# Gated delta rule: blocked elimination of matrix and right-hand side in one pass in place of a formed inverse

## The diff under test

At each level the kernel now multiplies the masked block once with two things side by side, the remaining matrix W and the right-hand side R (256 columns per head instead of 128), and subtracts the product from both. No inverse is kept; after seven levels R is the solution, and the product of inverse and right-hand side, its copy by ScalarE and the masks for the kept part are gone. The last level works on R alone and contracts 64 rows. State, queries and keys lie in one tile, so that each head's keys as the stationary side meet all three in one matmul of 384 columns. The factors of the keys' norms are put on other operands: the beta and norm factors are joined into one and go into the decay matrix. The steps stay 24.

```diff
-        B = [place(f"gdn{i}", [P, GH, P]) for i in range(14)]
+        sqk = place("state_q_k", [P, 3, HEADS, P])
+        state, q_in, k_in = (sqk[:, i] for i in range(3))
+        v_in, kd, pt, rows_d = (place(name, [P, GH, P]) for name in ("v_in", "kd", "pt", "rows_d"))
+        wr = place("w_r", [P, 2, GH, P])
+        W, R = wr[:, 0], wr[:, 1]
+        qo, ko = place("qo", [P, GH, P]), place("ko", [P, GH, P])
...
+        c_k, root_k = small[:, 40:44], small[:, 44:48]
...
+        def k_product(what):
+
+            return PS[:, 2:2 + GH, P * what:P * (what + 1)]
+
+        def level_bank(i, what):
+
+            return PS[:, 4 + i // 2, 2 * P * (i % 2) + P * what:2 * P * (i % 2) + P * (what + 1)]
+
+        def level_banks(what, width=P):
+
+            return PS[:, 4:6, :].rearrange("p b (i w c) -> p (b i) w c", i=2, w=2)[:, :, what, 0:width]
+
+        KS, KQ, KK = range(3)
...
-            for masks, first, row in ((levels, 0, 1), (keep, 1, 0)):
-
-                const(pool.memset(masks[:], 0.0))
-                for l in range(LEVELS):
-                    s = 1 << l
-                    n = P // (2 * s)
-                    m = masks[:, l, :].rearrange("p (n w) -> p n w", w=2 * s)
-                    const(pool.memset(m[:, :, s * first:s * (first + 1)], 1.0))
-                    const(pool.affine_select(out=m, in_=m, compare_op=ALU.is_ge, fill=0.0, base=-s * row,
-                                             pattern=[[-2 * s, n], [0, 2 * s]], channel_multiplier=1))
-                    const(pool.affine_select(out=m, in_=m, compare_op=ALU.is_ge, fill=0.0, base=s * (row + 1) - 1,
-                                             pattern=[[2 * s, n], [0, 2 * s]], channel_multiplier=-1))
-            const(pool.tensor_copy(m_masks[:, 0:META_LEVELS, :], keep[:, 0:META_LEVELS, :]))
-            const(pool.tensor_scalar(keep[:], keep[:], -1.0, 1.0, ALU.mult, ALU.add))
-            const(pool.tensor_tensor(strict[:], upper[:], ident[:], ALU.subtract))
+            const(pool.memset(levels[:], 0.0))
+            for l in range(LEVELS):
+                w = 1 << l
+                n = P // (2 * w)
+                m = levels[:, l, :].rearrange("p (n w) -> p n w", w=2 * w)
+                const(pool.memset(m[:, :, w:2 * w], 1.0))
+                const(pool.affine_select(out=m, in_=m, compare_op=ALU.is_ge, fill=0.0, base=0,
+                                         pattern=[[-2 * w, n], [0, 2 * w]], channel_multiplier=1))
+                const(pool.affine_select(out=m, in_=m, compare_op=ALU.is_ge, fill=0.0, base=w - 1,
+                                         pattern=[[2 * w, n], [0, 2 * w]], channel_multiplier=-1))
...
-                pool.wait_ge(S["norms_ready"], v + 1)
+                pool.wait_ge(S["k_factors"], 4 * v + 3)
                 pool.wait_ge(S["decay_exp"], v + 1)
-                pool.tensor_tensor(B[9][:], B[9][:], heads_of(norm_r[:, GH:]), ALU.mult).then_inc(S["decay_ready"], 1)
-                pool.wait_ge(S["beta_k_ready"], v + 1)
-                pool.wait_ge(S["nt_ready"], v + 1)
-
-                def level_mask(l):
-
-                    if l >= 2:
-                        pool.wait_ge(S["x_ready"], LEVELS * v + l - 1)
-                    pool.tensor_tensor(mask_buf[l % 2][:], over_heads(levels[:, l, :]), heads_of(beta_k), ALU.mult) \
-                        .then_inc(S["mask_ready"], 1)
-
-                pool.tensor_tensor(B[11][:], B[10][:], over_heads(strict[:]), ALU.mult).then_inc(S["z_masked"], 1)
-                level_mask(0)
-                level_mask(1)
-                pool.wait_ge(S["n_turned"], v + 1)
-                for l in range(LEVELS):
-                    pool.wait_ge(S["z_ready"], (LEVELS + 1) * v + l + 1)
-                    pool.tensor_tensor(kept[:], B[11][:], over_heads(keep[:, l, :]), ALU.mult).then_inc(S["z_kept"], 1)
-                    if l + 2 < LEVELS:
-                        level_mask(l + 2)
-                    if l == 3 and following is not None:
-                        stage(*following)
+                pool.tensor_tensor(rows_d[:], rows_d[:], heads_of(c_k), ALU.mult).then_inc(S["decay_ready"], 1)
+                if following is not None:
+                    stage(*following)
...
-                act.wait_ge(S["vn_product"], v + 1)
-                act.activation(B[10][:], bank(3), ACT.Copy).then_inc(S["vn_ready"], 1)
-                yield
...
+                dve.wait_ge(S["norms_ready"], v + 1)
+                dve.tensor_tensor(beta_k, bh, norm_r[:, GH:], ALU.mult).then_inc(S["k_factors"], 1)
+                dve.tensor_tensor(root_k, norm_e[:, GH:], norm_r[:, GH:], ALU.mult).then_inc(S["k_factors"], 1)
+                dve.wait_ge(S["k_factors"], 4 * v + 1)
+                dve.tensor_tensor(c_k, beta_k, norm_r[:, GH:], ALU.mult).then_inc(S["k_factors"], 1)
+                dve.tensor_scalar(nbeg, heads_half(hf, D_BEGIN), -1.0, None, ALU.mult).then_inc(S["nbeg_ready"], 1)
+                dve.wait_ge(S["k_factors"], 4 * v + 3)
+                dve.tensor_tensor(ged_k, heads_half(hf, D_END), c_k, ALU.mult).then_inc(S["k_factors"], 1)
                 dve.wait_ge(S["qkv_turned"], 3 * v + 3)
-                dve.tensor_tensor(B[6][:], bank(2), heads_of(bh), ALU.mult).then_inc(S["vb_ready"], 1)
-
-                dve.wait_ge(S["norms_ready"], v + 1)
-                dve.tensor_tensor(beta_k, bh, norm_r[:, GH:], ALU.mult).then_inc(S["beta_k_ready"], 1)
-                dve.tensor_tensor(ged_k, heads_half(hf, D_END), norm_r[:, GH:], ALU.mult).then_inc(S["kd_factor"], 1)
-                dve.wait_ge(S["beta_k_ready"], v + 1)
-                dve.scalar_tensor_tensor(nbeg, beta_k, -1.0, heads_half(hf, D_BEGIN), ALU.mult, ALU.mult) \
-                    .then_inc(S["nbeg_ready"], 1)
-                dve.wait_ge(S["kd_factor"], v + 1)
-                dve.tensor_tensor(B[5][:], bank(1), heads_of(ged_k), ALU.mult).then_inc(S["kd_ready"], 1)
-                yield
-                dve.wait_ge(S["kk_done"], v + 1)
+                dve.tensor_tensor(v_in[:], bank(1), heads_of(root_k), ALU.mult).then_inc(S["vb_ready"], 1)
+                dve.wait_ge(S["k_factors"], 4 * v + 4)
+                dve.tensor_tensor(kd[:], bank(0), heads_of(ged_k), ALU.mult).then_inc(S["kd_ready"], 1)
+                yield
+                dve.wait_ge(S["k_products"], v + 1)
                 dve.wait_ge(S["decay_ready"], v + 1)
-                dve.tensor_tensor(B[10][:], bank(3), B[9][:], ALU.mult).then_inc(S["nt_ready"], 1)
-                dve.wait_ge(S["kq_done"], v + 1)
-                dve.tensor_tensor(B[4][:], bank(4), B[9][:], ALU.mult).then_inc(S["pt_ready"], 1)
-                yield
-                dve.wait_ge(S["s_products"], 2 * v + 1)
+                dve.tensor_tensor(nt[:], k_product(KK), rows_d[:], ALU.mult).then_inc(S["nt_ready"], 1)
+                dve.tensor_tensor(pt[:], k_product(KQ), rows_d[:], ALU.mult).then_inc(S["pt_ready"], 1)
+                yield
+                yield
+
+                dve.wait_ge(S["nt_ready"], v + 1)
+                dve.tensor_tensor(X[:], nt[:], over_heads(levels[:, 0, :]), ALU.mult).then_inc(S["x_ready"], 1)
+                dve.wait_ge(S["vb_ready"], v + 1)
                 dve.wait_ge(S["nbeg_ready"], v + 1)
                 for b in range(GH):
-                    dve.scalar_tensor_tensor(B[0][:, b, :], bank(5)[:, b, :], nbeg[:, b:b + 1],
-                                             B[6][:, b, :], ALU.mult, ALU.add).then_inc(S["rhs_ready"], 1)
-                yield
-
-                dve.wait_ge(S["z_masked"], v + 1)
-                dve.tensor_tensor(B[11][:], B[11][:], over_heads(ident[:]), ALU.add).then_inc(S["z_ready"], 1)
+                    dve.scalar_tensor_tensor(R[:, b, :], k_product(KS)[:, b, :], nbeg[:, b:b + 1], v_in[:, b, :],
+                                             ALU.mult, ALU.add).then_inc(S["rhs_ready"], 1)
                 dve.wait_ge(S["n_turned"], v + 1)
-                dve.wait_ge(S["mask_ready"], LEVELS * v + 1)
-                dve.tensor_tensor(XB[0][:], bank(2), mask_buf[0][:], ALU.mult).then_inc(S["x_ready"], 1)
+                dve.tensor_copy(W[:], bank(1)).then_inc(S["w_ready"], 1)
                 yield
                 for l in range(LEVELS):
-                    dve.wait_ge(S["z_kept"], LEVELS * v + l + 1)
-                    dve.wait_ge(S["z_product"], LEVELS * v + l + 1)
-                    dve.tensor_tensor(B[11][:], kept[:], bank(1), ALU.subtract).then_inc(S["z_ready"], 1)
+                    dve.wait_ge(S["level_product"], LEVELS * v + l + 1)
+                    if l < LEVELS - 1:
+                        left = P - (2 << l)
+                        dve.wait_ge(S["w_ready"], LEVELS * v + l + 1)
+                        dve.tensor_tensor(W[:, :, 0:left], W[:, :, 0:left], level_banks(0, left), ALU.subtract) \
+                            .then_inc(S["w_ready"], 1)
+                    dve.wait_ge(*((S["r_ready"], LEVELS * v + l) if l > 0 else (S["rhs_ready"], GH * v + GH)))
```

(138 more changed lines are left out.)

13 lines of the change are left out of this document (4 added, 9 removed).

## The program it belongs to

```python
def gated_delta_rule_chunked(q, k, v, beta, g):
    """Chunked gated delta rule, S_t = a_t S_{t-1} (I - b_t k_t k_t^T) + b_t k_t v_t^T, o_t = S_t^T q_t.
    q, k: (B, T, H, DK) l2-normalised; v: (B, T, H, DV); beta, g (log decay): (B, T, H). T % CHUNK == 0. float32.
    """
    B, T, H, DK = q.shape
    DV = v.shape[-1]
    N = T // CHUNK

    def to_chunks(a):
        return a.reshape(B, N, CHUNK, H, a.shape[-1]).transpose(0, 1, 3, 2, 4)

    qc = to_chunks(q * (DK ** -0.5))
    kc = to_chunks(k)
    vc = to_chunks(v)
    bc = beta.reshape(B, N, CHUNK, H).transpose(0, 1, 3, 2)
    gc = jnp.cumsum(g.reshape(B, N, CHUNK, H).transpose(0, 1, 3, 2), axis=-1)

    incl = jnp.tril(jnp.ones((CHUNK, CHUNK), dtype=bool))
    strict = jnp.tril(jnp.ones((CHUNK, CHUNK), dtype=bool), k=-1)
    diff = gc[..., :, None] - gc[..., None, :]
    decay = jnp.exp(jnp.where(incl, diff, -jnp.inf))

    kb = kc * bc[..., None]
    a_mat = jnp.where(strict, jnp.einsum('bnhid,bnhjd->bnhij', kb, kc) * decay, 0.0)
    eye = jnp.broadcast_to(jnp.eye(CHUNK, dtype=jnp.float32), a_mat.shape)
    t_mat = lax.linalg.triangular_solve(a_mat, eye, left_side=True, lower=True, unit_diagonal=True)
    u = jnp.einsum('bnhij,bnhjd->bnhid', t_mat, vc * bc[..., None])
    w = jnp.einsum('bnhij,bnhjd->bnhid', t_mat, kb * jnp.exp(gc)[..., None])
    qk = jnp.einsum('bnhid,bnhjd->bnhij', qc, kc) * decay
    q_dec = qc * jnp.exp(gc)[..., None]
    k_dec = kc * jnp.exp(gc[..., -1:] - gc)[..., None]
    g_last = jnp.exp(gc[..., -1])

    def step(state, inp):
        u_n, w_n, qk_n, qd_n, kd_n, gl_n = inp
        v_new = u_n - jnp.einsum('bhcd,bhde->bhce', w_n, state)
        o_n = jnp.einsum('bhcd,bhde->bhce', qd_n, state) + jnp.einsum('bhij,bhje->bhie', qk_n, v_new)
        state = state * gl_n[..., None, None] + jnp.einsum('bhcd,bhce->bhde', kd_n, v_new)
        return state, o_n

    xs = tuple(jnp.moveaxis(a, 1, 0) for a in (u, w, qk, q_dec, k_dec, g_last))
    s0 = jnp.zeros((B, H, DK, DV), jnp.float32)
    _, o = lax.scan(step, s0, xs)
    return o.transpose(1, 0, 3, 2, 4).reshape(B, T, H, DV)
...
    qkv = jax.nn.silu(causal_dwconv(jnp.concatenate([q, k, v], axis=-1), conv_w)).astype(jnp.float32)
    q, k, v = jnp.split(qkv, [QK_DIM, 2 * QK_DIM], axis=-1)
    q = l2_norm(q.reshape(B, L, N_HEADS_A, HEAD_DIM_K))
    k = l2_norm(k.reshape(B, L, N_HEADS_A, HEAD_DIM_K))
    v = v.reshape(B, L, N_HEADS_A, HEAD_DIM_V)
    beta = jax.nn.sigmoid(b_logit.astype(jnp.float32))
    g = -jnp.exp(a_log.astype(jnp.float32)) * jax.nn.softplus(
        a_logit.astype(jnp.float32) + dt_bias.astype(jnp.float32))
    pad = (-N_META) % CHUNK
    padt = lambda a: jnp.pad(a, ((0, 0), (pad, 0)) + ((0, 0),) * (a.ndim - 2))
    o = gated_delta_rule_chunked(padt(q), padt(k), padt(v), padt(beta), padt(g))[:, pad:]
    zf = z.astype(jnp.float32).reshape(B, L, N_HEADS_A, HEAD_DIM_V)
    o = o * lax.rsqrt(jnp.mean(o * o, axis=-1, keepdims=True) + RMS_EPS) * o_norm_w.astype(jnp.float32) * jax.nn.silu(zf)
    y_a = o.reshape(B, L, V_DIM).astype(dt) @ w_proj_a
    ...
    merged = jax.nn.sigmoid(gate_a) * y_a + jax.nn.sigmoid(gate_b) * y_b
```

## Where the time went without the edit

| what | value |
|---|---|
| time, median of 3 | 2660.43 us (2660.03 to 2661.71) |
| the profiled execution | 2660.74 us, its span 2658.8 us |
| TensorE busy | 2612.6 us (98%) |
| VectorE busy | 1812.4 us (68%) |
| ScalarE busy | 999.5 us (38%) |
| GpSimd busy | 336.7 us (13%) |
| share of TensorE in the chain that ended last | 91% |
| 400 to 600 us: TensorE, VectorE, ScalarE, GpSimd busy | 200.00, 107.64, 52.69, 89.58 us |
| 400 to 600 us: granted TensorE clock, DMA share | 1.00, 0.32 |

### One profiled run, no edit

One profiled execution on the slowest core, in us unless ns is written; L12 is line 12 of the kernel. 1 busy time (PEld: TensorE's weight loads), 2 busy tenths in 40 slices (PEclk: granted clock), 3 DMA queues, 4 the chain that ended last, 5 costly groups with the idle time before them and its releaser, 6 DMA issues.

```text
span 2658.8 us, 43837 instructions
## 1 busy us (share of the span) xinstructions
PE 2612.6 (98%) x17358; PEld 2382.7 (90%) x17358; DVE 1812.4 (68%) x1715; ACT 999.5 (38%) x1016; POOL 336.7 (13%) x342
## 2 busy tenths in 40 slices
PE   8999999999999999999989999999999999999998
PEld 7999988888889977888879999999999998888886
DVE  4444555555553234558888888888888888888898
ACT  4443322222222232223354444444444444333334
POOL 5000034444442500110000000000000000000000
PEclk9999999999999999999999999999999999999999
DMA  4333323233333334779343444544454449866462
GB/s 140 100 90 93 86 82 93 83 91 85 88 91 95 107 91 153 242 264 329 128 148 124 154 157 148 178 151 156 148 181 150 154 150 344 275 198 219 162 203 102
DMA packets 346856, 400.86 MB, mean 151 GB/s; under 512 B 11625, under 2 KB 300562, under 8 KB 345618
## 3 DMA queue, kind: packets, MB, share of 16 engines
q1 hardware_dynamic: 287122, 335.39, 40.1%
q10 hardware_dynamic: 59664, 64.51, 7.1%
HBM read 328.02 MB, written 71.84 MB: 150 GB/s over the span
## 4 chain that ended last, share of the span: by engine, by line
PE 91%; DVE 3%; issue 2%; DMA 2%; ACT 1%; POOL 1%; SPq 0%; DVEq 0%; ACTq 0%; POOLq 0%
PE psum L2102 34%; PE psum L2420 10%; PE psum L2421 10%; PE psum L2422 10%; PE psum L2395 6%; PE psum L2397 6%; PE psum L2396 6%; PE psum L2256 2%; DMA dn_raw<-in_w_ffn_down 1%; PE psum L2262 1%; PE psum L2051 1%; PE psum L2079 1%; DMA w_raw<-in_w_proj_a 1%; PE psum L2335 1%; PE psum L2240 0%
## 5 line engine op out<-in xcount | busy, mean ns | idle before, releaser
L2102 PE MATMUL psum<-hn_hi,w_hi 128*128 128x264 f32 (+1 forms) x1600 | 450.6, 330 | 0.0
L2102 PE MATMUL psum<-hn_lo,w_hi 128*128 128x264 f32 (+1 forms) x1600 | 449.4, 330 | 0.0
L2102 PE MATMUL psum<-hn_hi,w_lo 128*128 128x264 f32 (+1 forms) x1600 | 448.6, 329 | 0.0
L1370 DVE TENSOR_TENSOR w_lo<-w_raw,w_hi 128x1024 fp32r<-128x1024 f32 x144 | 189.4, 1317 | 259.3 <-ACT w_hi L926 258.9
L926 ACT ACTIVATE w_hi<-w_raw 128x1024 fp32r<-128x1024 f32 x144 | 152.2, 1058 | 415.7 <-PE psum L2102 389.1
L2102 PEld LDWEIGHTS psum<-hn_hi,w_lo 128*128 128x128 f32 x1600 | 268.5, 188 | 22.8
L2102 PEld LDWEIGHTS psum<-hn_lo,w_hi 128*128 128x128 f32 x1600 | 268.8, 188 | 22.4 <-issue 0.7
L2102 PEld LDWEIGHTS psum<-hn_hi,w_hi 128*128 128x128 f32 x1600 | 268.8, 188 | 22.2 <-issue 0.2
L2395 PE MATMUL psum<-dn_hi,act_hl 128*128 128x512 f32 x616 | 240.9, 391 | 2.7 <-DVE dn_lo L1689 1.8
L2396 PE MATMUL psum<-dn_lo,act_hl 128*128 128x512 f32 x616 | 240.3, 390 | 0.0
L2397 PE MATMUL psum<-dn_hi,act_hl 128*128 128x512 f32 x616 | 240.2, 390 | 0.0
(11 more groups left out here) (353 smaller groups left out, 6276.0 us busy)
## 6 DMA issues: line engine op xcount, KB each, us to landing
w_raw<-in_w_in SPq DMA_DIRECT2D x144, 512.0 KB, 3.9
ffn_raw<-in_w_ffn_gate SPq DMA_DIRECT2D x44, 1024.0 KB, 7.1
ffn_raw<-in_w_ffn_up SPq DMA_DIRECT2D x44, 1024.0 KB, 6.5
dn_raw<-in_w_ffn_down SPq DMA_DIRECT2D x32, 1024.0 KB, 8.2
act_hl<-act_dram SPq DMA_DIRECT2D x56, 512.0 KB, 9.1
act_dram<-comb_hi ACTq DMA_DIRECT2D x22, 896.0 KB, 4.2
act_dram<-comb_lo ACTq DMA_DIRECT2D x22, 896.0 KB, 6.2
out_raw<-in_w_out SPq DMA_DIRECT2D x16, 1024.0 KB, 9.9
```

The costliest lines, as they stand in the source:

```text
L1370: dve.tensor_tensor(wlo[s][:], raw[s][:], whi[s][:].bitcast(F32), ALU.subtract).then_inc(S["lo_ready"], 1)
L2102: ins = pe.matmul(o, lhs, r, start=kt == 0 and i == 0, stop=kt == 4 * n_chunks - 1 and i == 2)
```

## Expected

TensorE time in the delta rule's stage was taken as the bound: +5.1, -0.9 and -0.1 us per half chunk, net +4.1, over eight halves +33 us, plus 3 us of waiting, gave 2696 us, between 2687 and 2708.

## On the chip

The edit cost 1.4% of the run time.

| | before | after |
|---|---|---|
| time, median of 4 | 2660.52 us (2660.03 to 2661.71) | 2696.61 us (2696.17 to 2697.42) |
| ratio, 95% interval | | 1.0135 [1.0123, 1.0147] |
| span of the profiled execution | 2658.8 us | 2694.8 us |
| TensorE, VectorE, GpSimd busy | 2612.6, 1812.4, 336.7 us | 2648.6, 1815.5, 160.8 us |

The kernel became 36.1 us slower. TensorE is busy 36.0 us longer, and the span is 36.0 us longer. GpSimd lost over half of its work, and nothing came of it.

A forecast was written before the change was run, and what follows sets the result against it.

The forecast's parts named there:

- six level groups per half with twice the columns, 8 halves: Delta rule levels: doubling the streamed columns costs 6 x 8 x 107 ns = +5.1 us per half chunk.
- the product of inverse and right-hand side dropped: Delta rule stage: one multiplication no longer needed, -0.9 us per half chunk.
- state, queries and keys behind one stationary side: Products with the keys: as many columns streamed as before, in fewer loads that were hidden already; no time change.
- halved shapes of the last level: Seventh level: product stays at 128 columns; the halved transposition ahead of it saves some 0.1 us per half chunk.
- TensorE waiting for the other engines: Ahead of level 0: VectorE's longer chain through the key factors may make TensorE wait, 3 us altogether.
- TensorE bounds the stage: Delta rule stage: TensorE waits only 2.6 us there, so VectorE, ScalarE and GpSimd work removed or moved is hidden.
- The price of a column: Float32 matmul records on TensorE: streaming sets their time, 429 ns per 512 columns, 107 ns per 128.
- weight loads are hidden: TensorE matmuls in the delta rule: streaming, not loading, holds the engine, so fewer loads save nothing.
- The rival: Level matmuls: loads hold short records, so 256 columns cost like 128; saves 21 us, 2639 us; faster given 0.03.
- the main term: Delta rule levels: twice the streamed columns in six groups per half chunk, +5.1 us each half.

## Looking back

### Why the prediction held in its sum, and which of its steps did not

The cause is TensorE's streamed columns. Before the change each of six doubling levels streamed 128 float32 columns per head; after it, 256. With the right-hand side left out of these products, and all of VectorE's work kept, the kernel took 2657.19 us instead of 2696.61: 39 us, where the change as a whole cost 36.1 us (2660.52 to 2696.61 us). From the other side, the kernel before with the level product run twice took 2713.73 us, 53 us more than its 2660.85. Some 43 us of these are the columns (48 groups of 2.02 instead of 1.12 us) and 10 us a cost of its own, told in the last section.

Each step of the prediction, with what the traces give (us; a group of matmuls is priced from its start to the start of the second gate matmul behind it):

| step | forecast | measured |
|---|---|---|
| six level groups per half with twice the columns, 8 halves | +41 | +40 (48 x 0.84) |
| the product of inverse and right-hand side dropped | -7 | -7 (8 x 0.89, its price in the trace before) |
| state, queries and keys behind one stationary side | 0 | -0.9 (8 x -0.11) |
| halved shapes of the last level | -0.8 | +3.4 to +3.8 |
| TensorE waiting for the other engines | +3 | about +1 |
| sum | +36 | +36 to +37 by the rows, +36.1 by the times |

The rows other than the first add up to between -3 and -4 us, and the kernel with the right-hand side left out of the level products, in which only these rows differ from the kernel before, was 3.7 us faster than it (2657.19 beside 2660.85 us).

**That TensorE bounds the stage: held.** Its waits in the stage were 2.6 us before and 3.4 us after, and the stage from its first to its last transposition grew from 495.6 to 531.7 us, by the whole of the difference. GpSimd's busy time fell from 336.7 to 160.8 us, and no gain is seen: TensorE waited for it in neither kernel.

**The price of a column: held.** It was read from records of 128 and 512 columns (101 and 429 ns from start to start) and taken as 107 ns per 128 columns. Eight records (four matmuls) of 256 columns then should occupy TensorE 0.86 us longer than eight of 128; the starts show 1.96 instead of 1.12 us.

**That weight loads are hidden: held.** The rival was that the load holds a record of 128 columns, so that one of 256 costs no more and three groups fewer per half make the kernel faster, 2639 us. With the two sides of the levels and the three of the keys in matmuls of their own, 512 more loads, the kernel took 2699.78 us, 3.2 us more. A load shows 190 ns in the profile, and 6 ns of it reach the path. The Trainium skill, "TensorE: Matmul & The Clock Gate", section "Step-by-step: what each phase is for", says that a load is pulled ahead of matmuls in flight when the row groups do not conflict or the load goes to the background buffer; by that, the loads should hardly be seen, and the trace agrees.

**That one stationary side for the keys changes nothing: off by a little.** Before, the three products with the keys and the one of queries and state made two blocks of 2.02 us each, and the transposition behind them took 0.67 us. Afterwards a block of 384 columns takes 2.81 us, and transposition and query product together 417.01 - 415.45 = 1.56 us. Less a gate matmul of 0.23 us in each, that is 4.02 against 3.91 us: 0.1 us per half saved, 0.9 us in all, where the forecast had nothing.

**That the halved shapes of the last level save 0.1 us per half: this step failed, and in sign.** The prediction took the 64-column transposition for cheaper and gave the product that contracts 64 rows no cost of its own. That product took 1.42 us where a full one takes 1.12. The matmuls just ahead of it and of the 64-column transposition lasted 0.09 us longer each. Together it is 0.48 us per half. With both put back to full size the kernel took 2693.17 us instead of 2696.61. The cost lies at the borders: the first weight load of the halved product started only with its own matmul (387.93 and 387.94 us), and so did the load behind it (389.02 us), where the full product's first load started 0.24 us ahead. The Trainium skill, "TensorEngine Tiling (Array Packing)", section "Key Properties", says that changing the tiling mode drains TensorE; by that rule each halved shape among full ones must pay at its entry and its exit, and the trace agrees: 0.32 instead of 0.23 us between starts ahead of it, and 389.02 - 387.94 = 1.08 instead of 0.81 us from its start to the next gate matmul. That a drain is the reason is not shown by a run of its own: none has halved shapes without the switch.

**That TensorE waits 3 us for VectorE ahead of the first level: failed too.** It never waits for VectorE in the changed stage. VectorE's second update took 680 ns in each of 48 groups and stood in nobody's way. There is one wait of 3.4 us, in the first half, for ScalarE's square of the queries: the joined product of the keys needs it one step earlier than the product with the state did before. TensorE's granted clock behind the wait was 0.70 in 3.4 us and 0.66 in the next 2 us, a mix of its levels of 1.2 and 2.4 GHz. The kernel before had a wait of 2.6 us in its first half, and a clock of 0.79 in the 7 us around it, so only about 1 us of this is new, with the slower matmuls behind each wait counted.

That the main term was right is no luck; that the total landed within 1 us of the forecast is. The halved shapes cost 4.2 to 4.6 us more than forecast, and three smaller errors took about as much off: some 2 us less waiting, 0.9 us in the products of the keys and 0.8 us in the price of the columns.

### What to carry to other kernels

When TensorE is the bound and its weight loads are hidden, count streamed columns, and count them in both records of a float32 matmul. Joining operands behind one stationary side saved next to nothing here (6 ns for each load). Carrying a right-hand side as wide as the matrix through every level of a doubling scheme costs its columns at each level, where a formed inverse is applied once. Work taken from an engine for which TensorE does not wait, as from GpSimd here, brings nothing. A matmul of half the rows in the midst of full ones was not a cheaper one; look at the starts of its neighbours before taking the small shape.

### What the runs showed of the hardware that was not expected

- **Half-size matmuls among full ones cost more.** Eight float32 records of 64 rows and 128 columns held TensorE 1.42 us to the second matmul behind, eight of 128 rows 1.12 us; each entry into a halved shape lengthened the gap ahead of it from 0.23 to 0.32 us. Behind the first the records followed each other every 0.11 us in both; the weight load at either border of the halved shape started only with its own matmul.
- **A longer loop body can bring back instruction loading.** Running the level product twice put 192 more TensorE records (96 matmuls and 96 loads) into each pass of the loop over chunks. Instruction packets rose from 47 to 75 and their volume from 0.77 to 1.23 MB, and TensorE stood still 2.94, 2.87 and 2.27 us at the three returns of the loop. The kernel before has some 1390 such records in a pass. The changed kernel with W and R, and state, queries and keys, in matmuls of their own has 160 more, and 48 packets and no such waits; where between 160 and 192 more the edge lies is not shown. The Trainium skill, "Runtime: NRT & Kernel Launch", section "Instruction fetch mechanics", says that instructions come in blocks of 16 KiB, 256 instructions, and that a taken branch whose target is not in the current window of two blocks forces a fetch before execution goes on. 28 more packets with 0.46 MB, 16 KB each, agree with the block and the fetch; the window of two blocks does not fit, as a pass of some 1390 records returned without a wait and without more packets.
- **A short stop costs more than itself.** After 3.38 us of idle TensorE, in the first half of the changed kernel, the granted clock was 0.70 for 3.4 us, and the four products with the keys of 384 columns each took 343.99 - 339.61 = 4.38 us to the second matmul behind it instead of 2.81.
